# First loads on two queues, a norm weight on ScalarE, and sums placed inside the next unit, in a decoder layer on 8 cores

### What does this kernel compute?

```python
def parallel_mixer(xn, pos, past_kv, s0_re, s0_im, p):
    z = xn @ p['w_in']
...
    q = rope_partial(rmsnorm(q, p['q_norm']), pos) * (HEAD_DIM ** -0.5)
    k = rope_partial(rmsnorm(k, p['k_norm']), pos)
...
    y, h_re, h_im = s5_scan(u, s0_re, s0_im, p)
    zs = jax.nn.gelu(y.reshape(B, L, SSM_WIDTH))
    ssm_out = zs * jax.nn.sigmoid(zs @ p['w_glu'] + p['b_glu'])
    mixed = jnp.concatenate([rmsnorm(attn, p['attn_out_norm']), rmsnorm(ssm_out, p['ssm_out_norm'])], axis=-1)
    return mixed @ p['w_out'], new_kv, h_re, h_im

def decoder_layer(x, pos, past_kv, s0_re, s0_im, conv_buf, mkv, p):
    mix, new_kv, h_re, h_im = parallel_mixer(rmsnorm(x, p['norm_mix']), pos, past_kv, s0_re, s0_im, p)
    h = x + mix
    h = h + cross_attention(rmsnorm(h, p['norm_x']), mkv, p)
    f, new_conv = conv_ffn(rmsnorm(h, p['norm_ffn']), conv_buf, p)
    return h + f, new_kv, h_re, h_im, new_conv
```

### Which lines change?

- The two halves of the first weight panel are issued on ScalarE's queue, behind `cols`; the two halves of the first x chunk stay on SyncE's queue.
- ScalarE, right after squaring chunks 1 to 3, multiplies them by the norm weight, with eight activations a chunk; VectorE keeps chunk 0 and the tail.
- `state_weights` runs in two halves: three of its six operations before `head_norm(8)` and three after it; `scaled_ones`, the memory rows' gain and their fold move within VectorE's order.
- ScalarE's first `input_weights` step comes one unit earlier, and `other_token_roots` behind it.
- TensorE takes the first three units interleaved, and `head_sums` of key unit 13, `gate_sums`, the last `query_sums` and the second sum of the start come inside or behind the following unit.

```diff
--- before.py
+++ after.py
@@ -360,8 +360,9 @@
     x_ld = [sem(f"x_ld{i}") for i in range(4)]
 
     x_sq, x_h, x_st, x_g, x_e, x_et = (sem("x_" + n) for n in ("sq", "h", "st", "g", "e", "et"))
-    w_half, x_half, xt_ld, rope_c_ld, rope_t_ld, wg_ld, rt_ld, rt_rt, rt_n = (
-        sem(n) for n in ("w_half", "x_half", "xt_ld", "rope_c_ld", "rope_t_ld", "wg_ld", "rt_ld", "rt_rt", "rt_n"))
+    w_half, x_half = sem("w_half"), sem("x_half")
+    xt_ld, rope_c_ld, rope_t_ld, wg_ld, rt_ld, rt_rt, rt_n = (
+        sem(n) for n in ("xt_ld", "rope_c_ld", "rope_t_ld", "wg_ld", "rt_ld", "rt_rt", "rt_n"))
     set_ = sem("set")
 
     z_st, z_v, z_rt, z_n, z_T = (sem("z_" + n) for n in ("st", "v", "rt", "n", "T"))
@@ -503,16 +504,9 @@
         def first_panel(kind):
             return UNITS[unit_of(kind)][-1][0]
 
-        def half(n):
-
-            return slice(4 * n, 4 * n + 4), slice(4 * WB * n, 4 * WB * n + 4 * WB)
-
-        ks, ws = half(0)
-        sp.dma_start(stage[0][:, ks], I["xc"][0][:, ks]).then_inc(x_half, 16)
-        sp.dma_start(slot(0)[:, ks].rearrange("p k n -> p (k n)"), I["w_in"][PANELS[0][1]][:, ws]).then_inc(w_half, 16)
-        ks, ws = half(1)
-        sp.dma_start(stage[0][:, ks], I["xc"][0][:, ks]).then_inc(x_ld[0], 16)
-        sp.dma_start(slot(0)[:, ks].rearrange("p k n -> p (k n)"), I["w_in"][PANELS[0][1]][:, ws]).then_inc(w_ld[0], 16)
+        for n in range(2):
+            ks = slice(4 * n, 4 * n + 4)
+            sp.dma_start(stage[0][:, ks], I["xc"][0][:, ks]).then_inc(x_ld[0] if n else x_half, 16)
         sp.dma_start(mats[:], I["mats"]).then_inc(mats_ld, 16)
         weights(1, 2)
         sp.dma_start(stage[1][:], I["xc"][1]).then_inc(x_ld[1], 16)
@@ -703,6 +697,9 @@
         def chunk_squares(i):
             act.wait_ge(x_ld[i], 16)
             squares_of(i)
+            for k in range(KT):
+                ins = nc.scalar.activation(XW[:, k, CHUNK * i:CHUNK * i + CHUNK], stage[i][:, k], ACT.Copy, scale=col("norm_mix", k))
+            ins.then_inc(x_g, 1)
 
         def token_roots(c):
 
@@ -715,6 +712,9 @@
             nc.scalar.activation(RT[0:EX, 14:15], RT[0:EX, 14:15], ACT.Sqrt, scale=1.0 / EPS).then_inc(rt_rt, 1)
 
         act.dma_start(cols[:], I["cols"]).then_inc(cols_ld, 16)
+        for n in range(2):
+            ks, ws = slice(4 * n, 4 * n + 4), slice(4 * WB * n, 4 * WB * n + 4 * WB)
+            act.dma_start(slot(0)[:, ks].rearrange("p k n -> p (k n)"), I["w_in"][PANELS[0][1]][:, ws]).then_inc(w_ld[0] if n else w_half, 16)
         nc.scalar.activation(pieces[:, 0:1], eps[:], ACT.Sqrt)
         act.wait_ge(x_half, 16)
         squares_of(0, slice(0, KT // 2))
@@ -781,15 +781,18 @@
                         bank[6 + a][rows, 0:2 * P].rearrange("c (m j h) -> c m j h", m=2, j=CH), ACT.Copy)
             ins.then_inc(y_c, 1)
 
-        steps = {unit_of("U", 1): [step_sizes], unit_of("K", 3): [step_angles], unit_of("VX", 1): [memory_squares],
-                 unit_of("U", 7): [other_token_roots]}
+        steps = {unit_of("U", 1): [(step_sizes,)], unit_of("K", 3): [(step_angles,)], unit_of("VX", 1): [(memory_squares,)],
+                 WB_AT[0]: [(input_weights, 0), (other_token_roots,)]}
         for c in range(4):
             if c < 3:
-                steps[unit_of("V", 2 * c + 1)] = [chunk_squares, c + 1]
+                steps[unit_of("V", 2 * c + 1)] = [(chunk_squares, c + 1)]
         between = {}
         for y in range(2):
-            for at, step in ((WB_AT[y] + 1, input_weights), (MZ_AT[y], impulses), (UT_AT[y], chunks), (Y_AT[y], outputs)):
-                (between if at in EXTRA else steps)[at] = [step, y]
+            for at, step in ((WB_AT[y], input_weights), (MZ_AT[y], impulses), (UT_AT[y], chunks), (Y_AT[y], outputs)):
+                if at in EXTRA:
+                    between[at] = (step, y)
+                elif at != WB_AT[0]:
+                    steps[at] = [(step, y)]
 
         q = 0
         for i, (kind, g, t, x, _) in enumerate(UNITS[:unit_of("MK")]):
@@ -835,8 +838,7 @@
                 if UNITS[i - 1][:3] == ("K", 2, 0):
                     token_roots(UNITS[i - 1][3])
                 head_root(KQ.index(i - 1))
-            if i in steps:
-                step, *y = steps[i]
+            for step, *y in steps.get(i, ()):
                 step(*y)
 
 
@@ -1068,14 +1070,10 @@
             link(nc.vector.tensor_scalar(o, a, s1, s2, op0, *([op1] if op1 else [])))
 
 
-        def gain(c, ks=range(KT)):
+        def first_gain(ks):
 
             for k in ks:
-                ins = nc.vector.tensor_scalar(XW[:, k, CHUNK * c:CHUNK * c + CHUNK], stage[c][:, k], col("norm_mix", k), None, ALU.mult)
-                if c == 0:
-                    ins.then_inc(x_g, 1)
-            if c:
-                ins.then_inc(x_g, 1)
+                nc.vector.tensor_scalar(XW[:, k, 0:CHUNK], stage[0][:, k], col("norm_mix", k), None, ALU.mult).then_inc(x_g, 1)
 
         def gain_tail():
             dve.wait_ge(xt_ld, 16)
@@ -1109,10 +1107,9 @@
             ins.then_inc(rt_n, 1)
 
         dve.wait_ge(cols_ld, 16)
-        dve.wait_ge(x_half, 16)
-        gain(0, range(4))
-        dve.wait_ge(x_ld[0], 16)
-        gain(0, range(4, KT))
+        for n in range(2):
+            dve.wait_ge(x_ld[0] if n else x_half, 16)
+            first_gain(range(4 * n, 4 * n + 4))
         fold(0)
 
 
@@ -1271,7 +1268,7 @@
             tt(tv, pq[1], bx[0])
             nc.vector.tensor_tensor(wv[1], wv[1], tv, ALU.add).then_inc(wb, 1)
 
-        def state_weights():
+        def state_weights(j):
 
             dve.wait_ge(wb, 1)
             dve.wait_ge(x_st, 4)
@@ -1279,9 +1276,11 @@
             cx = [Cin[:, j].unsqueeze(2).to_broadcast([P, GH, 9, 16]) for j in range(2)]
             t9 = t1[:].rearrange("p (g d h) -> p g d h", g=GH, d=9)
             flat = CA[:, 1].rearrange("p g d h -> p (g d h)")
-            tt(CA[:, 0], pw[0], cx[0])
-            tt(t9, pw[1], cx[1])
-            tt(CA[:, 0], CA[:, 0], t9, ALU.subtract)
+            if j == 0:
+                tt(CA[:, 0], pw[0], cx[0])
+                tt(t9, pw[1], cx[1])
+                tt(CA[:, 0], CA[:, 0], t9, ALU.subtract)
+                return
             tt(CA[:, 1], pw[0], cx[1])
             tt(t9, pw[1], cx[0])
             nc.vector.scalar_tensor_tensor(flat, flat, -1.0, t1[:], ALU.mult, ALU.subtract).then_inc(ca, 1)
@@ -1331,6 +1330,9 @@
             for k in range(KT):
                 ins = nc.vector.tensor_scalar(XM[:, k], XM[:, k], col("norm_mem", k), None, ALU.mult)
             ins.then_inc(x_g, 1)
+
+        def memory_fold():
+
             for m, n in enumerate((4, 2, 1)):
                 nc.vector.tensor_tensor(XMsq[:, 0:n], XMsq[:, 0:n], XMsq[:, n:2 * n], ALU.add).then_inc(x_h, 1)
                 dve.wait_ge(x_h, 12 + m + 1)
@@ -1356,18 +1358,11 @@
             eye = ident[0:16, 0:16].unsqueeze(1).to_broadcast([16, 16, 16])
             tt(DI[:], eye, col("ssm_d", 0, 16)[0:16].unsqueeze(2).to_broadcast([16, 16, 16]))
 
-        def next_gain(c):
-
-            dve.wait_ge(x_ld[c], 16)
-            gain(c)
-
         for c in range(4):
             row_means(c)
             token_scales(c)
             head_norm(2 * c)
-            if c < 3:
-                next_gain(c + 1)
-            else:
+            if c == 3:
                 gain_tail()
             head_norm(2 * c + 1)
             if c < 3:
@@ -1375,9 +1370,9 @@
             rotate(2 * c)
             rotate(2 * c + 1)
             (discretise, powers, chunk_weights, lambda: token_scales(4))[c]()
+        state_weights(0)
         head_norm(8)
-        state_weights()
-        scaled_ones()
+        state_weights(1)
         head_norm(9)
         rotate(8)
         states(0)
@@ -1387,9 +1382,11 @@
         head_norm(13)
         states(1)
         rotate(12)
+        rotate(13)
+        scaled_ones()
+        memory_gain()
         feedthrough()
-        rotate(13)
-        memory_gain()
+        memory_fold()
         final_states()
         for q in range(14, 20):
             head_norm(q)
@@ -1470,8 +1467,8 @@
                 .then_inc(g_n, 1)
         add_key_squares(2)
         masked(1)
+        add_key_squares(3)
         memory_norm(2)
-        add_key_squares(3)
         dve.wait_ge(rt_rt, 6)
         nc.vector.reciprocal(RM[:], RM[:]).then_inc(rt_n, 1)
         copy_p(1)
@@ -1872,15 +1869,17 @@
 
         for i in range(unit_of("MK")):
             kind, g, ct, x, _ = UNITS[i]
-            if i == 1:
+            if i in (1, 2):
                 continue
             if i == 0:
-                main(0, range(4))
-                main(1, range(4))
-                main(0, range(4, KT))
-                main(1, range(4, KT))
+                for n in range(4):
+                    for u in range(2):
+                        main(u, range(2 * n, 2 * n + 2))
+                main(2, range(3))
                 window_sums(0)
                 head_sums(0)
+                main(2, range(3, KT))
```

(15 more changed lines are left out.)

### What did one profiled run look like?

The page is one execution under the profiler, slowest core; times in us unless marked ns, Lnnn a source line. Parts: engine busy times, 40 slices in busy tenths (PEclk is TensorE's granted clock), DMA queues, the critical chain, the costliest instruction groups (busy, mean ns, idle before and its releaser), DMA issues.

```text
span 470.3 us, 9145 instructions; the slowest of 8 cores (463.6 to 470.3 us)
## 1 busy us (share of the span) xinstructions
PE 454.7 (97%) x3590; PEld 399.0 (85%) x3590; DVE 286.2 (61%) x917; ACT 148.3 (32%) x363; POOL 54.5 (12%) x122
## 2 busy tenths in 40 slices
PE   9899999998798999999999999989999999999997
PEld 8788888875476678888778889977999999999997
DVE  2574999986878946863756424364257777775000
ACT  3245423024112152337264361234234333332000
POOL 0000089170200009200000000000000000000000
PEclk9999999999799998999999999999999999999999
DMA  8992000302233058949723309999287888755870
GB/s 236 311 327 105 0 3 0 90 2 80 71 118 113 4 177 113 156 128 308 306 91 102 136 19 323 324 341 362 105 275 279 293 295 288 263 200 189 296 253 23
DMA packets 17738, 83.52 MB, mean 178 GB/s; under 512 B 2988, under 2 KB 6172, under 8 KB 10496
## 3 DMA queue, kind: packets, MB, share of 16 engines
q1 hardware_dynamic: 16016, 81.04, 52.1%
q0 software_dynamic: 1536, 1.78, 2.7%
q10 hardware_dynamic: 144, 0.12, 0.1%
HBM read 80.61 MB, written 1.72 MB: 175 GB/s over the span
## 4 chain that ended last, share of the span: by engine, by line
PE 75%; DVE 8%; DMA 8%; ACT 6%; issue 2%; SPq 0%; DVEq 0%; ACTq 0%
PE pair L1731 61%; DMA W<-in_w_xq 5%; DMA W<-in_w_in 2%; PE pair L1687 2%; DVE rs L1133 2%; PE pair L1778 1%; DMA mask<-in_mask 1%; ACT Sm L890 1%; DVE CA L1065 1%; PE pair L1822 1%; PE pair L2152 1%; PE pair L2124 1%; PE pair L2007 1%; PE pair L1676 1%; DVE t L1065 1%
## 5 line engine op out<-in xcount | busy, mean ns | idle before, releaser
L1731 PE MATMUL pair<-XW,W 128*128 128x258 f32 (+4 forms) x448 | 100.5, 378 | 1.8 <-DMA W<-in_w_in 1.8
L1731 PE MATMUL pair<-W,XW 128*128 128x256 f32 x432 | 97.8, 381 | 0.0
L1731 PE MATMUL pair<-XB,W 128*128 128x134 f32 x832 | 96.5, 277 | 0.9 <-DMA W<-in_w_xq 0.9
L1731 PEld LDWEIGHTS pair<-XB,W 128*128 128x128 f32 x832 | 95.8, 189 | 1.1 <-DMA W<-in_w_xq 1.1
L1731 PEld LDWEIGHTS pair<-XW,W 128*128 128x128 f32 x448 | 78.8, 194 | 18.7 <-issue 6.6
L1731 PEld LDWEIGHTS pair<-W,XW 128*128 128x128 f32 x432 | 80.9, 190 | 12.5 <-issue 1.8
L1731 PE MATMUL pair<-A,W 128*128 128x134 f32 x352 | 40.5, 277 | 0.0
L1731 PEld LDWEIGHTS pair<-A,W 128*128 128x128 f32 x352 | 40.4, 189 | 0.0
L1051 ACT ACTIVATE cv<-UB,cols 128x134 f32<-128x134 f32 x44 | 21.9, 499 | 52.0 <-DVE UB L1611 43.1
L1133 DVE RECIPROCAL rs<-rs 128x258 f32<-128x258 f32 (+3 forms) x20 | 32.4, 1619 | 9.3 <-ACT rs L729 9.3
L1731 PE MATMUL pair<-XA,W 128*128 128x134 f32 x256 | 29.8, 277 | 0.0
(11 more groups left out here) (366 smaller groups left out, 573.0 us busy)
## 6 DMA issues: line engine op xcount, KB each, us to landing
W<-in_w_up SPq DMA_DIRECT2D x22, 1024.0 KB, 6.2
W<-in_w_down SPq DMA_DIRECT2D x16, 704.0 KB, 5.2
W<-in_w_in SPq DMA_DIRECT2D x9, 1024.0 KB, 5.7
W<-in_w_xkv SPq DMA_DIRECT2D x8, 1024.0 KB, 13.9
W<-in_w_out SPq DMA_DIRECT2D x4, 1024.0 KB, 5.1
W<-in_w_xq SPq DMA_DIRECT2D x4, 1024.0 KB, 13.7
W<-in_w_xo SPq DMA_DIRECT2D x4, 1024.0 KB, 21.9
stage<-in_xc SPq DMA_DIRECT2D x3, 1032.0 KB, 16.9
```

The costliest lines, as they stand in the source:

```text
L1731: ins = nc.tensor.matmul(out, *pairs[k], start=k == (6 if early else 0), stop=k == (5 if early else len(pairs) - 1))
```

### How fast was the old version?

| | before |
|---|---|
| time, median of 2 runs | 472.73 us (471.26 to 474.2) |
| the profiled execution: time, span | 472.53 us, 470.3 us |
| spans of the eight cores | 463.6 to 470.3 us |
| TensorE (PE) matmul busy | 454.7 us, 97% |
| VectorE (DVE) busy | 286.2 us, 61% |
| ScalarE (ACT) busy | 148.3 us, 32% |
| HBM traffic over the span | 82.3 MB, 175 GB/s |

### What happened to the run time?

Run time went down by 1.1%.

The changed kernel takes 466.98 us (median of 11 runs) against 471.83 us for the kernel before, timed beside it (10 runs). The ratio is 0.9887, with a 95% interval of 0.9868 to 0.9907: 1.1% faster, about 5.3 us (the two medians differ by 4.9 us). Runs in which one die's clock was disturbed are left out of every ratio here, though they stay in the medians and the counts.

The account below looks back on a forecast made before the run. TensorE was taken to bound the kernel, its matmuls busy for 454.7 of 470.3 us. Six waits make 8.0 us, the panel 1 us, sum 9 us; 8 us was taken after new waits: 464.7 us, range 461.0 to 469.5 us.

Parts of the forecast that it names:

- the split: Between two key norms: three of six 1.36 us VectorE operations run ahead, second norm about 4 us sooner, 3.0 us wait goes.
- new waits: Where VectorE runs close behind TensorE: small new waits return some gain, so 8 us is taken instead of 9 us.
- the first panel: At the start: the 1.8 us wait for the first panel's second half goes in part, counted as 1 us.
- the late sums: TensorE's waits of 0.8, 0.7 and 0.7 us for sums: covered by parts of a following unit.
- The early copy of the input weights: TensorE's 1.4 us wait for copied input weights goes, as the copy no longer stands behind the next unit's eviction.
- the key unit's squares: TensorE's 1.4 us wait for the squares of a key unit: covered by the unit put ahead.
- ScalarE's 24 added operations: At the start: about 10 us more on ScalarE, busy for 32%, with three banks for TensorE; counted as nothing.
- ScalarE's blocks of 5 us and a later panel: Opposing case: blocks delay evictions and norms in three chunks, first panel lands later; 474 us, no separate chance given.

### Why was the prediction right, and where a step was not?

The prediction was 464.7 us with a range of 461.0 to 469.5, most likely within 2%. The measured 466.98 us lies inside, 2.3 us above the point; the gain was 5.3 us where 8 were forecast. The main cause of the measured outcome is the splitting of the state weights around a key norm: made alone in the kernel before, it takes the 3.0 us wait for ScalarE's `pieces` away and gives a ratio of 0.9901, 4.7 us of the 5.3 us measured; undone alone in the changed kernel, it gives a ratio of 0.9967 against 0.9887, 3.8 us back. Several other steps gained or lost about 3 us and nearly cancel. That the number came out as near as it did is partly luck: the split brought 1.7 us more than was counted for it and 1 us had been taken off the sum for new waits, while the first panel came out about 4 us worse than counted and the late sums 1 to 2.

- **Six VectorE operations of 1.36 us stood between two norms; moving three of them ahead brings the second norm 4 us sooner and removes 3.0 us.** Right in mechanism, too small in size. With the split alone the second norm began 18.0 us behind the first transposes of the input weights, against 22.1 us before, and the wait went on every core. The stretch from those transposes to the first state products shows its price: on five cores it had been an even 26.3 us and fell to 23.3 with the split alone, by 3.0 us. The other three had taken 27.8 to 29.0 us, since the wait had also lowered TensorE's clock there (0.83, 0.83 and 0.66 granted from 120 to 130 us, 1.00 on the five), and the slowest core of the profile before was one of them. The prediction had no term for the clock.
- **The early copy of the input weights removes 1.4 us, the key unit's squares 1.4 us.** Right. With the split alone the stretch up to the first state products took 23.3 us, with the whole change 21.7 us, a difference of 1.6 us; the stretch behind it, up to the chunk products of `CA`, went from 38.0 to 36.5 us.
- **The sums waiting 0.8, 0.7 and 0.7 us are covered by parts of a following unit.** The waits went, but most of their time did not; this step failed. The 0.8 us and the 0.7 us for the gate's sums lie in the stretch from the transposes of `Ysb` to those of the sample scores, which took 57.9 us before and 57.5 after on the lowest of the eight cores, so about 0.4 of 1.5 us came through there. (The medians of 58.5 and 58.7 us also hold a lowered clock, on two cores before and on four after.) TensorE reached the next product sooner and then waited 1.6 us, on every core, for VectorE's copy of the probabilities, which stands behind a memory norm with a reciprocal of 1.75 us. With the copy put ahead of that norm the wait vanished and the lowest core took 55.8 us; the ratio was 0.9848. In the stretch behind it, where the other 0.7 us lie, 0.5 us came through.
- **The first panel on a second queue takes 1 of the 1.8 us of its wait away.** Wrong in sign; this is the step that failed most. The wait grew, from 1.4 to 3.6 us over the cores to 3.1 to 6.6 us. With the panel put back on SyncE's queue, and all else kept, the ratio was 0.9822 against 0.9887, so its place costs about 3.1 us; moved alone in the kernel before, it gave a ratio of 1.0049, 2.3 us. The prediction counted the bytes and the bandwidth, but not the order in which the loads are served. In one queue the panel is ahead of `mats`, the second panel and the next x. In a second queue it shares the DMA engines with all of them: with those loads held back its halves landed a median of 9.9 us after issue, without that 12.2 us. The Trainium skill, in DMA: Bandwidth & Descriptors, section Queues, rings and completion order, says that each DMA engine goes round-robin between the queue rows that have work, a packet at a time. These landings agree with that. They do not explain the first half: with the other loads held back TensorE's first unit began at 11.0 us, without that at 11.6, and in the kernel before at 9.0, so most of that delay has another cause, which stays open.
- **ScalarE's 24 added operations cost nothing.** Right: ScalarE's busy time grew by 9.7 us, and a chunk still takes 22.5 us of TensorE, as before (the second value units of the first two chunks began 22.53 us apart in both kernels). The interleaved first units, for which nothing was counted, brought nothing either: with the panel put back the start took 100.8 us, against 100.4 and 100.8 us in the two kernels without them (the kernel before, and that with the split alone).
- **Against it stood ScalarE's blocks of 5 us and a later panel, at 474 us.** Half of that came true: the panel was later and the start took about 3 us more, while the blocks delayed nothing.

The parts add up: -4.7 for the split, -1.6 and -1.5 for the copy and the squares, -0.3 in the last two stretches and +3.1 for the panel make -5.0 us, against -5.3 us by the ratio. It is an estimate, as the first and the last term are parts of the kernel's time, clock and all, and the others are medians over cores.

### What carries over to other kernels?

In this kernel the place in one DMA queue worked as a priority. What is needed first was best issued first in the queue that also holds the later loads; in a queue of its own it was served beside them, not ahead of them, and the halves of 1 MB at the start landed on average 2.3 us later for it.

Where an engine waits for the other between two long blocks of its own work, look for a part of the second block that is ready and move it into that gap. Moving a consumer behind other work only pays if its next input is in time as well: read who releases the instruction behind it before counting the gain.

### What did the runs show of the hardware?

A wait costs TensorE more than its length, on some cores. The rows below give start and end, length, PE's busy us with its instructions, the granted clock, the DMA share and GB/s. The changed kernel, core 5, at the start:

```profile
8.00:14.00 6.00, 0.00 (x0) 0.81 1.02 312
14.00:20.00 6.00, 5.80 (x17) 0.62 0.96 324
20.00:26.00 6.00, 6.00 (x32) 1.00 0.97 316
```

After 6.6 us of waiting PE works at a mean granted clock of 0.62, between the levels of 1.2 GHz (0.5) and 2.4 GHz (1.0), and its first 32 matmuls take 9.35 us. In the kernel with SyncE's other loads held back, core 0 ran the same 32 in 7.20 us behind a wait of 2.5 us.

The kernel before, core 7, around the 3.0 us wait for `pieces` (here the busy times are those of PE, PEld, DVE, ACT and POOL):

```profile
120.00:130.00 10.00, 7.04 (x18) 3.45 (x18) 7.73 (x12) 2.52 (x6) 3.87 (x8) 0.66 0.28 99
```

The kernel before, core 5, in the same stretch, PE alone:

```profile
120.00:130.00 10.00, 7.03 (x50) 1.00 0.30 106
```

The same wait of the same kernel in the same execution left the clock at 0.66 on one core and at 1.00 on the other. In the timeline of the kernel before, the eight matmul records behind the wait span 4.69 us on core 7 and 2.46 us on core 5. The 3.0 us wait lowered the clock on three of eight cores in that execution and on six of eight in the kernel with only the panel moved; the 2.5 us wait with the state weights whole again lowered it on four. With the split alone there was no such wait, and the clock from 120 to 130 us was 1.00 on all eight. The Trainium skill, in TensorE: Matmul & The Clock Gate, section What's actually happening, says that a gate sets the array's clock by how busy the array has been recently; these rows agree. A wait is not the only thing that lowers it: on core 0 of the kernel before it was 0.84 from 182 to 190 us, with PE busy all of the time, and no run tests why.

How much this is worth can be read from the executions behind the split's ratio. The cores that kept the full clock throughout (3 of 40 before, 19 of 32 with the split alone) took 464.3 us on average before and 461.6 with it, 2.7 us less, about the length of the wait. Over all cores the average fell from 467.7 to 462.7 us, by 5.0 us. So by this estimate removing a wait of 3.0 us gave its length back and about 2 us of clock on top, on the average core and not only on the slowest. This is how the split alone came to 4.7 us.
